# Attention stage of a two-layer decoder step: the next pair's projection issued in twelve stretches of 18 matmuls instead of 24 pieces of 9

## The chip, the cores and the metric

The kernel runs on one core of a Trainium2 chip. The metric is device time in microseconds (us), the median of the runs; of the kernel before there are three, 2842.42, 2842.77 and 2848.19 us.

## The reference

The reference computes one inference step of a two-layer trunk for a prompt of 1024 tokens and 8 samples of 4 tokens each. All of it is float32, with a model width of 1024.

- Layer 0 is a convolution mixer (input projection to 2560 columns, depthwise convolutions, output projection) and a feed-forward block.
- Layer 1 is attention with 16 heads of 64 columns and a feed-forward block. This is the stage of the change.
- A final normalisation follows.

In the attention every query reads keys at distances 0, d, 2d, ... up to a window, for the three branches (128, 1), (512, 4) and (2048, 16). A penalty that grows with the distance is added to each score, a softmax is taken, and the three branches are merged by their softmax sums:

```python
q, k, v = qkv_split(rms_norm(h), w_qkv)             # three projections 1024 -> 1024
s = einsum(q, k) / sqrt(64) - slope * distance       # masked outside the window
p = exp(s - max(s)); o = (p @ v) / sum(p)            # per branch, then merged
y = att @ w_o                                        # output projection, residual add
```

The samples do the same against 2048 cached rows each.

## The kernel before

The stages follow one another: mixer, first feed-forward block, attention, output projection, second feed-forward block. Each engine has its own program, and semaphores tie them together. The change touches TensorE's program of the attention stage alone.

**Pairs.** Attention goes over eight pairs of heads. `pairs` (L405) writes the body as a loop of three rounds with two pairs in each (pairs 0 to 5), and pairs 6 and 7 after the loop. The three branches are merged into one softmax by a bias table, `wt`, so a pair computes 1024 x 1024 causal scores for each of its two heads.

**Steps.** TensorE works a pair off in eight steps, s = 0 to 7. Step s treats the query block b = 7 - s of 128 queries against (b + 1) x 128 keys. Steps 0 to 3 have two chunks of up to 512 keys (`CHUNKS[s] == 2`), steps 4 to 7 have one. In a step TensorE issues, in this order:

1. `scores(s, 1)` (L735), the second chunk of this step's scores, where there is one. It waits until VectorE has read both score banks of the first chunk (`sc_free`).
2. `weigh(s - 1)` (L789), the probabilities of the step before times the values; in step 0 `turn_values` (L799), which transposes the pair's values, in its place. `weigh` waits until VectorE and ScalarE have copied all transposed probabilities out of PSUM (`ta_free`, `tb_free`), and in steps 0 and 4 for ScalarE's copy of the output bank (`o_free`).
3. In step 5 `turn_sample` (L808 to L813), and in steps 0, 1, 3, 5 and 7 a part of the samples' attention, `sample_phase` (L819 to L848).
4. `scores(s + 1, 0)`, the first chunk of the next step; in step 7 that of the next pair.
5. `turn(s, 0)` (L774), transposes of up to four 128 x 128 blocks of the probabilities for each head, and in steps 0 to 3 `turn(s, 4)`, the rest. Head 0 goes to one PSUM bank (`reg`, copied out by VectorE at L1517), head 1 to another (`ob`, copied out by ScalarE at L1040). `turn(s, 4)` waits until the copies of `turn(s, 0)` have left the banks.

Step 7 is followed by two transposes of the samples' result (L879) and `weigh(7)`.

**The pieces.** Between these, TensorE issues the q, k and v projections of the next pair. `filler(n)` (L742, its matmuls are L753) is one of 24 pieces: projection x = n // 8, chunk k = n % 8 of the contraction, 9 matmuls of 352 columns. The pieces go in the order of n; piece 7, 15 and 23 end a projection. Before, step s issues piece 3s after `weigh`, piece 3s + 1 after `sample_phase`, and piece 3s + 2 after `turn(s, 0)`. Pair 7 has no pieces.

**VectorE in a step.** It takes the bias onto the scores and reduces their minimum (`neg_scores`, L1494 and L1499), scales the exponentials (`norm`, L1509 and L1510), copies the first transposed blocks (`turned(s, 0)`, L1517), then does `neg_scores` of the next step's first chunk, and only then `turned(s, 4)`. At a pair's end it writes the next pair's VT (L1476) and the samples' result (L1591). ScalarE does the exponentials (L1033), its half of the copies (L1040), the outputs (L1051) and the rounding of a projection's weights (`qkv_hi`, L388), and GpSimd the remainder of those weights (`qkv_lo`, L393).

Of the kernel before, what the change touches and what calls it, by code (L numbers as in the profile page):

```python
# [109 lines left out]
STEPS = 8  # L110
# [3 lines left out]
PHASE = {0: 0, 1: 1, 3: 2, 5: 3, 7: 4}  # L114
NPH = len(PHASE)
NSF = NPH - 1

T_VROW, T_LO, T_HI, T_SPT, T_SO = 0, {}, {}, None, None
_n = 1
# [58 lines left out]
def build(nc, xT, wstream, par, ident_d, ones_d, stA, stB, stF, kv, wtab, sbias, cache_k, cache_v,  # L178
# [3 lines left out]
    with ExitStack() as ctx:  # L182
# [411 lines left out]
        def _(pe):  # L594
# [133 lines left out]
            def scores(pr, s, c):  # L728

                b, lo = STEPS - 1 - s, 512 * c  # L730
                w = min(512, P * (b + 1) - lo)
                pe.wait_ge(sc_free, pr.n(2 * (CHUNK0[s] + c) + 1, 2 * NCH))
                for hh in range(2):
                    rows = slice(HD * hh, HD * hh + HD)
                    mm = nc.tensor.matmul(S[hh][:, 0:w], QT[pr.par][rows, b * P:(b + 1) * P],  # L735
                                          KT[pr.par][rows, lo:lo + w], start=True, stop=True)
                mm.then_inc(sc_full, 1)

            def pair(pr):
                k_t = KT[pr.par]  # L740

                def filler(n):  # L742

                    if pr.last:
                        return
                    x, k = divmod(n, KD)
                    if k == 0:
                        pe.wait_ge(aw_lo, pr.n(x + 1, 3))
                        pe.wait_ge(d_free, pr.n(x + 3, 3))
                    w = w_sp[:, pr.slot(x)]  # L750
                    for wh, xh in ((0, 0), (0, 1), (1, 0)):
                        for t in range(NT):
                            mm = nc.tensor.matmul(dense[:, t, :], w[:, wh, k * P:(k + 1) * P],  # L753
                                                  xs[:, xh, k, t * TS:(t + 1) * TS],
                                                  start=(k == 0 and wh + xh == 0), stop=(k == KD - 1 and wh == 1))
                    if k == KD - 1:
                        mm.then_inc(d_full, 1)
# [8 lines left out]
                def turn(s, lo):  # L766

                    b = STEPS - 1 - s
                    for hh in range(2):
                        if lo == 0:  # L770
                            pe.wait_ge(p_ok, pr.n(2 * s + hh + 1, 2 * STEPS))
                        t_open(hh, (T_LO if lo == 0 else T_HI)[s])
                        for kb in range(lo, min(b + 1, lo + 4)):
                            mm = nc.tensor.transpose(TP[hh][:, (kb - lo) * P:(kb - lo + 1) * P],  # L774
                                                     neg_s[:, hh, kb * P:(kb + 1) * P], ident[:, :])
                        mm.then_inc((ta_full, tb_full)[hh], 1)

                def weigh(s):

                    b = STEPS - 1 - s  # L780
                    used = T_HI.get(s, T_LO[s]) + 1
                    pe.wait_ge(ta_free, pr.n(used + 1, NTA))
                    pe.wait_ge(tb_free, pr.n(used + 1, NTB))
                    if s in (0, 4):
                        pe.wait_ge(o_free, pr.n(s // 4 + 1, 2))
                    for kb in range(b + 1):
                        for hh in range(2):
                            rows = slice(HD * hh, HD * hh + HD)
                            mm = nc.tensor.matmul(O[rows, (b % 4) * P:(b % 4 + 1) * P], vrow[:, kb, rows],  # L789
                                                  pT[:, hh, kb, :], start=(kb == 0), stop=(kb == b))  # L790
                    mm.then_inc(pv_ok, 1)

                def turn_values():

                    pe.wait_ge(d_free, pr.n(3, 3))
                    for hh in range(2):
                        t_open(hh, T_VROW)
                        for t in range(4):
                            mm = nc.tensor.transpose(TP[hh][:, t * P:(t + 1) * P],  # L799
                                                     VT[:, (4 * hh + t) * P:(4 * hh + t + 1) * P], ident[:, :])  # L800
                        mm.then_inc((ta_full, tb_full)[hh], 1)

                def turn_sample():

                    pe.wait_ge(sp_ok, pr.n(1, 1))
                    t_open(0, T_SPT)
                    for t in range(4):
                        mm = nc.tensor.transpose(TP[0][:, t * P:(t + 1) * P], sps[:, t * P:(t + 1) * P], ident[:, :])  # L808
                    mm.then_inc(ta_full, 1)
                    t_open(1, T_SPT)  # L810
                    for t in range(4, KT_TILES):
                        nc.tensor.transpose(TP[1][:, (t - 4) * P:(t - 3) * P], sps[:, t * P:(t + 1) * P], ident[:, :])
                    nc.tensor.transpose(TP[1][0:NS, 3 * P:4 * P], sps[:, NKEY:NKEYS], ident[:, :]).then_inc(tb_full, 1)  # L813
# [38 lines left out]
                for s in range(STEPS):  # L852
                    if CHUNKS[s] == 2:
                        scores(pr, s, 1)
                    if s == 0:
                        turn_values()
                    else:
                        weigh(s - 1)
                    if s == 5:
                        turn_sample()  # L860
                    filler(3 * s)
                    if s in PHASE:
                        sample_phase(s)
                    filler(3 * s + 1)
                    if s < STEPS - 1:
                        if s in PHASE:
                            pe.wait_ge(ss_free, pr.n(PHASE[s] + 2, NSF))
                        scores(pr, s + 1, 0)
                    elif not pr.last:
                        pe.wait_ge(so_ok, pr.n(1, 1))  # L870
                        scores(Pair(pr.i, pr.c + 1), 0, 0)
                    turn(s, 0)
                    filler(3 * s + 2)
                    if CHUNKS[s] == 2:
                        turn(s, 4)
                pe.wait_ge(so_ok, pr.n(1, 1))
# [6 lines left out]
            pe.wait_ge(d_free, 3)  # L883
            scores(Pair(None, 0), 0, 0)
            pairs(pe, pair)

            pe.wait_ge(ta_free, NTA * NPAIR + 1)
# [342 lines left out]
        def _(dve):  # L1230
# [271 lines left out]
            def pair(pr):  # L1502
# [17 lines left out]
                def sample_scores(c):  # L1520
# [9 lines left out]
                    if c == 1:  # L1530
                        dve.wait_ge(ss_free, pr.n(PHASE[3] + 2, NSF))
                        nc.vector.tensor_tensor(snm[:, 2:3], snm[:, 0:1], snm[:, 1:2], ALU.min).then_inc(sp_neg, 1)

                for s in range(STEPS):
# [28 lines left out]
                    if s == 7:  # L1563
                        dve.wait_ge(ss_full, pr.n(PHASE[7] + 1, NPH))
                        dve.wait_ge(ss_free, pr.n(PHASE[5] + 2, NSF))
                        nc.vector.tensor_tensor(so[:, :, :], S[0][:, 0:256].rearrange("p (x c) -> p x c", c=P),
# [197 lines left out]
```

## Time and profile before

| | us |
|---|---|
| median of the runs | 2842.77 |
| the profiled execution's own time | 2845.18 |
| its span, first to last instruction | 2843.3 |
| PE busy in the span | 2633.9 (93%) |
| attention: pairs 0 to 6, and pair 7 | 566.2, and 75.0 |

The profile shows one execution. PE is TensorE's matmuls, PEld its weight loads, DVE is VectorE, ACT ScalarE, POOL GpSimd. A row of a timeline is a run of instructions of one line: start, time, engine, line, result<-operands, shapes and count, and in brackets how long the engine sat idle before it and what ended that.

### The profile page before, as it was taken

To read this page: it belongs to the slowest core of one execution; us is meant where nothing else is said; L and a number is where in the kernel's file an instruction comes from. 1 tells how busy PE (TensorE), PEld (TensorE's weight loads), DVE (VectorE), ACT (ScalarE), POOL (GpSimd) and SP (SyncE) were. 2 spreads that over 40 slices of the span, in tenths; PEclk is the share of its full clock that TensorE was granted. 3 is DMA by queue.
4 is the path that set the end of the run, shared out by engine and by line. 5 is a ranking of instruction groups with operands and counts; after the bars stand their busy time and mean duration, and the time that the engine had idled before them with its cause. 6 is when DMAs were issued, how large, how long until landed. Compare 5 with 4: busy or idle time off the path is not lost.

```text
span 2843.3 us, 43024 instructions
## 1 busy us (share of the span) xinstructions
PE 2633.9 (93%) x17426; PEld 2480.9 (87%) x17426; DVE 1455.0 (51%) x2044; ACT 616.1 (22%) x876; POOL 779.2 (27%) x432
## 2 busy tenths in 40 slices
PE   6978588999999999989999999969899999999996
PEld 6978588999999999987777777748899999999995
DVE  6999834444444444455655555662344444444444
ACT  4100123111111111133333333332311111111111
POOL 5333323333333333340100010123243333333332
PEclk9988799999999999999999999989999999999998
DMA  5442265544445444642434343323111111111111
GB/s 191 163 147 89 89 81 175 180 174 165 168 160 181 150 176 165 214 167 93 161 120 163 134 163 138 137 104 139 38 45 45 45 45 45 45 45 46 46 47 61
DMA packets 65211, 337.00 MB, mean 119 GB/s; under 512 B 22528, under 2 KB 23424, under 8 KB 58368
## 3 DMA queue, kind: packets, MB, share of 16 engines
q1 hardware_dynamic: 65024, 334.20, 33.9%
q8 instruction: 154, 2.52, 0.4%
q14 instruction: 33, 0.27, 0.0%
HBM read 315.88 MB, written 152.25 MB: 165 GB/s over the span
## 4 chain that ended last, share of the span: by engine, by line
PE 82%; DVE 14%; issue 2%; ACT 1%; POOL 1%; DMA 0%; DVEq 0%; POOLq 0%; SPq 0%; ACTq 0%
PE reg L615 43%; PE reg L631 18%; PE reg L753 9%; DVE g L1291 5%; PE reg L735 3%; PE ob L789 2%; DVE spare L1291 2%; PE reg L774 1%; PE reg L710 1%; PE ob L774 1%; PE reg L842 1%; PE reg L829 1%; POOL acc L1135 1%; DVE rst L1247 0%; DVE nmx L1499 0%
## 5 line engine op out<-in xcount | busy, mean ns | idle before, releaser
L615 PE MATMUL reg<-xs,w_sp 128*128 128x352 f32 x8928 | 1481.1, 327 | 96.8 <-DVE xs L1260 35.5
L615 PEld LDWEIGHTS reg<-xs,w_sp 128*128 128x128 f32 x8928 | 1469.1, 191 | 107.9 <-issue 81.9
L373 POOL TENSOR_TENSOR w_sp<-w_raw,w_sp 128x1024 fp32r<-128x1024 f32 x172 | 428.8, 2493 | 1054.5 <-ACT w_sp L368 1052.8
L631 PE MATMUL reg<-hid,w_sp 128*128 128x352 f32 x3168 | 514.3, 323 | 0.0
L631 PEld LDWEIGHTS reg<-hid,w_sp 128*128 128x128 f32 x3168 | 511.5, 188 | 0.0
L368 ACT ACTIVATE w_sp<-w_raw 128x1024 fp32r<-128x1024 f32 x172 | 182.4, 1060 | 1222.5 <-PE reg L615 816.0
L1271 DVE TENSOR_TENSOR h<-reg,h 128x1056 f32<-128x1056 f32 x192 | 241.4, 1257 | 380.9 <-PE reg L631 235.1
L753 PE MATMUL reg<-xs,w_sp 128*128 128x352 f32 x1512 | 283.4, 335 | 0.0
L1401 DVE TENSOR_TENSOR g<-reg,rst 128x1056 f32<-128x1056 f32 x44 | 55.4, 1259 | 423.9 <-PE reg L615 423.9
L753 PEld LDWEIGHTS reg<-xs,w_sp 128*128 128x128 f32 x1512 | 243.6, 191 | 16.4 <-issue 15.8
L393 POOL TENSOR_TENSOR w_sp<-w_raw,w_sp 128x1024 fp32r<-128x1024 f32 x21 | 49.9, 2374 | 511.1 <-ACT w_sp L388 487.1
L1291 DVE SCALAR_TENSOR_TENSOR g<-g,pt,g 128x1024 f32<-128x1024 f32 x90 | 156.1, 1734 | 2.9
L1186 POOL TENSOR_TENSOR sil<-sil,rst 128x1056 f32<-128x1056 f32 x44 | 90.5, 2058 | 217.2 <-ACT sil L983 217.2
L1435 DVE TENSOR_TENSOR tmp<-reg,sil 128x1056 f32<-128x1056 f32 x44 | 55.3, 1258 | 151.1 <-POOL sil L1186 79.6
L735 PE MATMUL reg<-KT,QT 64*128 64x512 f32 (+3 forms) x384 | 92.7, 560 | 36.8 <-issue 12.3
L983 ACT ACTIVATE sil<-acc 128x1056 f32<-128x1056 f32 x44 | 47.9, 1088 | 342.5 <-DVE acc L1426 342.5
L1517 DVE COPY pT<-reg 128x512 f32<-128x512 f32 (+1 forms) x96 | 53.5, 557 | 130.6 <-PE reg L774 130.1
L1414 DVE SCALAR_TENSOR_TENSOR acc<-g,pt,acc 128x1024 f32<-128x1024 f32 x88 | 113.1, 1285 | 12.0 <-DVE acc L1412 1.5
L1040 ACT ACTIVATE pT<-ob 128x512 f32<-128x512 f32 (+1 forms) x96 | 47.2, 492 | 321.4 <-PE ob L774 321.4
L1033 ACT ACTIVATE neg_s<-neg_s,nmx 128x896 f32<-128x896 f32 (+7 forms) x128 | 98.2, 768 | 67.4 <-DVE nmx L1499 65.5
L1494 DVE CUSTOM_DVE_ANT_0 neg_s<-reg,wt 128x512 f32<-128x512 f32 (+1 forms) x192 | 107.2, 558 | 6.6
L1390 DVE TENSOR_TENSOR hid<-tmp,hid 128x1056 fp32r<-128x1056 f32 x44 | 100.4, 2282 | 2.3 <-ACT hid L986 2.3
(160 smaller groups left out, 1715.3 us busy)
## 6 DMA issues: line engine op xcount, KB each, us to landing
w_raw<-in_wstream SPq DMA_DIRECT2D x193, 512.0 KB, 3.3
out_sk<-in_cache_k SPq DMA_DIRECT2D x16, 4088.0 KB, 16.3
out_sv<-in_cache_v SPq DMA_DIRECT2D x16, 4088.0 KB, 16.7
kvr<-in_kv SPq DMA_DIRECT2D x16, 2048.0 KB, 7.9
kvr<-in_kv SPq DMA_DIRECT2D x16, 1536.0 KB, 6.2
wt<-in_wtab SPq DMA_DIRECT2D x16, 512.0 KB, 5.3
h<-in_xT SPq DMA_DIRECT2D x4, 1056.0 KB, 10.7
h_spill<-h SPq DMA_DIRECT2D x8, 528.0 KB, 2.6
```

The costliest lines, as they stand in the source:

```text
L368: nc.scalar.activation(w_sp[:, u % 3, 0, :], w_raw[:, u % 3, :], ACT.Copy).then_inc(w_hi, 1)
L373: nc.gpsimd.tensor_tensor(w_sp[:, u % 3, 1, :], w_raw[:, u % 3, :], w_sp[:, u % 3, 0, :].bitcast(F32), ALU.subtract).then_inc(w_lo, 1)
L615: mm = nc.tensor.matmul(out[:, t, :], w[:, wh, k * P:(k + 1) * P], xs[:, xh, k, t * TS:(t + 1) * TS], start=(n == 0 and wh + xh == 0), sto ...
L631: mm = nc.tensor.matmul(out[:, t, :], w[:, wh, kk * 512 + m * P:kk * 512 + (m + 1) * P], hid[:, par_g, kk, xh, t * TS:(t + 1) * TS], start ...
L735: mm = nc.tensor.matmul(S[hh][:, 0:w], QT[pr.par][rows, b * P:(b + 1) * P], KT[pr.par][rows, lo:lo + w], start=True, stop=True)
L753: mm = nc.tensor.matmul(dense[:, t, :], w[:, wh, k * P:(k + 1) * P], xs[:, xh, k, t * TS:(t + 1) * TS], start=(k == 0 and wh + xh == 0), s ...
L1033: nc.scalar.activation(neg_s[:, hh, 0:w], neg_s[:, hh, 0:w], ACT.Exp, bias=nmx[:, m, hh:hh + 1], scale=-1.0, accum_out=lsum[:, 0, hh:hh + ...
L1271: nc.vector.tensor_tensor(tok(h[:, m, :]), region(r), tok(h[:, m, :]), ALU.add).then_inc(free, 1)
L1291: chain(nc.vector.scalar_tensor_tensor(out=y, in0=src, scalar=w, in1=y, op0=ALU.mult, op1=ALU.add))
L1390: nc.vector.tensor_tensor(hid[:, g % 2, c, 1, :], tmp[:, :], hid[:, g % 2, c, 0, :].bitcast(F32), ALU.subtract).then_inc(hid_lo, 1)
L1414: chain(nc.vector.scalar_tensor_tensor(out=y, in0=src, scalar=w, in1=y, op0=ALU.mult, op1=ALU.add))
L1494: nc.vector.tensor_tensor_reduce(out=neg_s[:, hh, lo:lo + w], in0=S[hh][:, 0:w], in1=wt[:, hh, t0:t0 + w], scale=-1.0, scalar=3.0e38, op0= ...
```

## The change

A table `PIECES` says which pieces follow `weigh` ("values") and which come ahead of the next scores ("scores"). Odd steps have two pieces at either place, even steps two ahead of the scores alone, and no piece follows `turn(s, 0)` any more. All 24 pieces stay, in the same order.

```diff
+PIECES = {}
+_n = 0
+for _s in range(STEPS):
+    for _where in (("values", "scores") if _s % 2 else ("scores",)):
+        PIECES[_s, _where] = (_n, _n + 1)
+        _n += 2
...
-                    filler(3 * s)
+                    for n in PIECES.get((s, "values"), ()):
+                        filler(n)
                     if s in PHASE:
                         sample_phase(s)
-                    filler(3 * s + 1)
+                    for n in PIECES[s, "scores"]:
+                        filler(n)
...
                     turn(s, 0)
-                    filler(3 * s + 2)
                     if CHUNKS[s] == 2:
                         turn(s, 4)
```

## Rows read from the trace of the kernel before

**Rows 1.** The page: busy time of the engines; shares of the chain that ended last.
```profile
PE 2633.9 (93%) x17426; PEld 2480.9 (87%) x17426; DVE 1455.0 (51%) x2044; ACT 616.1 (22%) x876; POOL 779.2 (27%) x432
PE 82%; DVE 14%; issue 2%; ACT 1%; POOL 1%; DMA 0%; DVEq 0%; POOLq 0%; SPq 0%; ACTq 0%
```

**Rows 2.** Windows, pairs 0 to 6 and pair 7: length, busy times, clock, DMA.
```profile
1290.80:1857.00 566.20, 538.49 (x4640) 423.53 (x4640) 324.28 (x1014) 185.61 (x437) 47.51 (x20) 0.98 0.39 142
1857.00:1932.00 75.00, 50.14 (x430) 31.21 (x428) 49.40 (x130) 28.48 (x59) 19.32 (x8) 0.79 0.24 86
```

**Rows 3.** The chain in pair 4, steps 1 and 2: start, us, what.
```profile
1633.08 1.65 PE reg L753 x9
...
1640.32 1.45 PE reg L753 x9
...
1644.76 3.10 PE reg L753 x18
```

**Rows 4.** Timeline of pair 4, from `turn(2, 0)` to `weigh(2)`.
```profile
1648.86 0.66 PE L774 MATMUL reg<-ident,neg_s 128*128 128x128 f32 x4
...
1649.55 0.69 DVE L1517 COPY pT<-reg 128x512 f32<-128x512 f32 x1 [0.39 <-PE reg L774]
...
1651.87 0.49 PE L735 MATMUL reg<-KT,QT 64*128 64x128 f32 x4
...
1652.30 1.53 PE L789 MATMUL ob<-pT,vrow 128*64 128x128 f32 x24
```

**Rows 5.** The same timeline, `turn(s, 0)` and `weigh(s)` of steps 0 and 3.
```profile
1626.92 0.66 PE L774 MATMUL reg<-ident,neg_s 128*128 128x128 f32 x4
...
1631.12 1.97 PE L789 MATMUL ob<-pT,vrow 128*64 128x128 f32 x32
...
1659.76 0.66 PE L774 MATMUL reg<-ident,neg_s 128*128 128x128 f32 x4
...
1663.05 1.31 PE L789 MATMUL ob<-pT,vrow 128*64 128x128 f32 x20 [0.52 <-DVE pT L1517]
```

**Rows 6.** The same timeline, steps 4 and 5.
```profile
1668.25 0.66 PE L774 MATMUL reg<-ident,neg_s 128*128 128x128 f32 x4
...
1669.87 0.59 ACT L1051 ACTIVATE att<-ob 128x512 f32 x1
...
1670.71 1.09 PE L789 MATMUL ob<-pT,vrow 128*64 128x128 f32 x16
...
1678.37 0.55 PE L774 MATMUL reg<-ident,neg_s 128*128 128x128 f32 x3
...
1680.64 0.88 PE L789 MATMUL ob<-pT,vrow 128*64 128x128 f32 x12
```

**Rows 7.** Timeline of pair 7, which has no pieces, step 5.
```profile
1917.91 0.55 PE L774 MATMUL reg<-ident,neg_s 128*128 128x128 f32 x3
...
1919.46 0.88 PE L789 MATMUL ob<-pT,vrow 128*64 128x128 f32 x12 [0.67 <-ACT pT L1040]
```

**Rows 8.** Timeline from pair 4 into pair 5, inside a round.
```profile
1693.18 1.13 PE L735 MATMUL reg<-KT,QT 64*128 64x512 f32 x4
...
1697.63 1.11 DVE L1591 COPY att<-reg 64x16 f32 x4
...
1698.47 2.37 POOL L393 TENSOR_TENSOR w_sp<-w_raw,w_sp 128x1024 fp32r<-128x1024 f32 x1 [15.30 <-ACT w_sp L388]
1698.80 0.66 PE L799 MATMUL reg<-ident,VT 128*128 128x128 f32 x4 [1.01 <-DVE att L1591]
...
1699.74 1.11 DVE L1499 TENSOR_TENSOR nmx<-nmx 128x1 f32<-128x1 f32 x1
...
1704.57 1.13 PE L735 MATMUL reg<-KT,QT 64*128 64x512 f32 x4 [1.65 <-DVE vnew L1545]
```

**Rows 9.** Timeline from pair 3 into pair 4, across the loop's turn.
```profile
1611.07 0.44 PE L789 MATMUL ob<-pT,vrow 128*64 128x128 f32 x4
...
1617.97 2.08 PE L735 MATMUL reg<-KT,QT 64*128 64x512 f32 x4 [6.46 <-issue]
```

## The prediction

> **What bounds the kernel now.** I read the page first. TensorE is busy 93% of the span and carries 82% of the chain that ended last [rows 1]: work taken from it, or a hole put into it, moves the end. The change lies in the attention, so the windows of that stage come next. Pairs 0 to 6 take 566.20 us with TensorE busy for 538.49 (95%), VectorE for 324.28 (57%) and ScalarE for 185.61 (33%), at a mean granted clock of 0.98 [rows 2]. TensorE is the bound there on the whole, but 57% of VectorE is a chain of short operations, each waiting for TensorE or holding it up. So the question is what the pieces cover. Pair 7 shows it, since it has none: 75.00 us with TensorE busy for 50.14, clock 0.79 [rows 2]. Last came the timeline of one pair on all engines, pair 4, with every wait and how near to one each place without a wait is. Distances below are in us from t, the start of `turn(s, 0)` of the step.
>
> **What is moved.** No instruction is added or removed, no DMA, and no piece passes a wait of SyncE or GpSimd in a new order: pieces 7 and 15, on which the projections' read-outs and weight roundings of steps 2 and 5 hang, are issued at the place they had. Eight of the 24 pieces of a pair leave the place behind `turn(s, 0)`, one in each step. One more leaves the place between `turn_values` and the small transpose of step 0, for the end of the same step. By count, steps 1, 3, 5 and 7 had two pieces between `weigh` and the next `turn` and now have four; steps 0, 2, 4 and 6 keep two.
>
> **What a moved piece costs where it goes.** A stretch of 9 ahead of other matmuls takes 1.65 us, one of 18 takes 3.10 [rows 3]. A piece appended to another costs 3.10 - 1.65 = 1.45 us. In the odd steps TensorE runs through from `weigh` to the next `turn` without a wait, so this is all on the path: 8 x 1.45 = 11.6 us a pair.
>
> **What it gives back where it left.** Between transposes the piece took 1.45 [rows 3]. If nothing waited there, the change would be even, give or take the 0.1 us by which 1.65 exceeds half of 3.10. What matters is how soon `weigh(s)` may start once the piece is gone.
>
> *Step 2.* Head 0's transposes start at t = 1648.86. VectorE's copy of them starts at t + 0.69; then come both `neg_scores` of the next chunk, and TensorE's `scores(3, 1)` waits for these until 1651.87, t + 3.01. `weigh(2)` follows at 1652.30, t + 3.44 [rows 4]. Nothing in this chain depends on the piece: it runs beside it. Without the piece TensorE waits for the copy ahead of `turn(2, 4)` and for VectorE ahead of `scores(3, 1)`, and `weigh(2)` stays at t + 3.44. Given back: 0.
>
> *Step 3.* `weigh(3)` stands at 1663.05 - 1659.76 = t + 3.29 and has already waited 0.52 us for VectorE's copy [rows 5]. Given back: 0.
>
> *Step 0.* `weigh(0)` stands at 1631.12 - 1626.92 = t + 4.20 [rows 5]. The chain of step 2 lets `scores(1, 1)` start at t + 3.01; it has three blocks of keys, about 0.85 us, where the one with a single block takes 1652.30 - 1651.87 = 0.43 [rows 4]. `weigh(0)` comes to t + 3.86. Given back: 0.34. Step 1, with two blocks, lies between steps 0 and 2; I take 0.12.
>
> *Step 4.* `weigh(4)` stands at 1670.71 - 1668.25 = t + 2.46. It also needs the output bank, which ScalarE has copied at 1669.87 + 0.59 - 1668.25 = t + 2.21 [rows 6], so it can start at about t + 2.30. Given back: 0.16.
>
> *Steps 5 and 6.* `weigh(5)` stands at 1680.64 - 1678.37 = t + 2.27 [rows 6]. In pair 7 the same step without its piece has 1919.46 - 1917.91 = 1.55, of which 0.67 is the wait for ScalarE's copy [rows 7]. Given back: 0.72. Step 6 has a block less to copy; I take 0.80.
>
> Together 0.34 + 0.12 + 0 + 0 + 0.16 + 0.72 + 0.80 = 2.14 us a pair, for seven pieces. The bounds for any one of them are 0 (VectorE's chain holds the whole place) and 1.45 (nothing waits). Steps 0 to 4 lie at the lower end by rows of their own; for steps 5 and 6 the row is pair 7's.
>
> *Step 7 and the pair's end.* Let X be the start of the next pair's first scores, 1693.18. VectorE's chain from there (next scores, VT, the four copies that end at 1697.63 + 1.11 = X + 5.56) sets `turn_values` at X + 5.62, after a wait of 1.01 us [rows 8]. It does not hang on the piece, which now lies ahead of X; it only widens the wait. But `weigh(7)` comes about 1.05 us sooner after X, so ScalarE's output copy and GpSimd's weight operation behind it do too. GpSimd's now runs from X + 5.29 to X + 7.66 and holds VectorE's small L1499, which starts at X + 6.56, for 1.11 us [rows 8]. It will end near X + 6.65; of the 1.11 I take 0.9 to go, and the scores' minima come that much earlier. After them the 18 matmuls (3.10) must run where one piece is now under way, so step 0's `scores(1, 0)` comes at about X + 10.84 instead of 1704.57 - 1693.18 = X + 11.39: 0.55 given back. This holds at four pair ends (0, 2, 4, 5). At 1 and 3 the loop turns, and TensorE starts again 6.46 us after it has stopped [rows 9]. It stops about 0.95 earlier after X, and the cold stretch of 18 in the next step 0 loses some 0.2: 0.75 given back. At the end of pair 6, the last with pieces, GpSimd's operation hangs on VectorE's copies and I take 0; the first pair's step 0 loses 0.2.
>
> One thing could spoil this: VectorE's four copies from PSUM now run under GpSimd's operation. The last of them overlapped it before (1698.47 lies inside 1697.63 + 1.11), and the four took no longer than 0.28 each [rows 8], so I take no loss; the other bound, all of them held until GpSimd is done, is 2.1 us at each of four pair ends, 8.5 us.
>
> **The sum.** 7 x (11.6 - 2.14) = 66.2; pair ends -4 x 0.55 - 2 x 0.75 = -3.7; the first step 0.2. That is +62.7 us. On the profiled execution's own 2845.18 us it makes 2907.9. That execution lies 2.4 us above the median of the runs shown, so on their 2842.77 it makes 2905.5, the predicted time. The cover lost is 8.9 us a pair, in holes of 0.7 to 1.5 us.
>
> **The rivals.**
>
> *The clock falls in the holes.* The granted clock means 0.98 in pairs 0 to 6 and 0.79 in pair 7 [rows 2], where TensorE is busy two thirds of the time. The new holes are short, at most about 1.5 us, with stretches of 3.1 us between them. The longest thin place is a pair's end: from X + 1.4 to X + 7.5 TensorE would have some 2.7 us of work. If the clock drops to its lower level there, the 18 matmuls behind take 6.2 instead of 3.1, and something of the next step too: 3 to 4 us at four pair ends, 12 to 16 in all, time 2917 to 2922. If it swung everywhere as in pair 7, the busy time would grow by 0.98/0.79 - 1 = 24%, 130 us, time near 3035. The Trainium skill ("TensorE: Matmul & The Clock Gate", section "A second HAM failure mode: psum-queue depth-cycling") tells of a kernel whose short idles between groups of matmuls made the clock swing between its levels; by that rule the second of these would come. Against it: step 3 waits 0.52 us [rows 5] and the pair ends 1.01 and 1.65 us [rows 8] at a mean of 0.98. 14% for the pair ends, 3% for everywhere.
>
> *The pieces are cheaper in long stretches and the holes shallower.* If every one of the nine stretches saved (21 separate ones before, 12 after) gives 0.1 us and each hole is 0.15 shallower than worked out, it is 7 x (0.9 + 1.2) = 15 less: 2891. For it speaks 1.65 against half of 3.10 [rows 3]; against it, that a piece between transposes took 1.45 already. 8%.
>
> *VectorE's chain paces the steps, not TensorE.* Then the matmuls are fill, and it is indifferent where they stand; what is left is GpSimd's earlier end, 4 x 0.95 us, and the saved stretches, 7 x 0.9: 2833, faster. It decides this way if the odd steps had holes of 2.9 us between `weigh` and `turn` for the moved pieces to fill. TensorE's 95% busy [rows 2] leaves 27.7 us of idle in the seven pairs, most of it at pair ends (6.46, 1.01, 1.65 [rows 8, 9]), so there is no room. 2%.
>
> *No measurable difference.* That needs the work to be even and every wait as before, against rows 4, 5 and 7. 2%.
>
> **How the numbers follow.** The forecast has 71%, with its own range 2896 to 2916. The range for 8 in 10 reaches to the shallower holes and the clock at the pair ends: 2892 to 2921. A difference of 0.2% (5.7 us) is about what a measurement of this kernel can tell from no change. Slower by more than that are the forecast, both forms of the clock and the shallow holes: 96%. Within 0.2%: 2%. Faster: 2%.
>
> **What the profile after would show.** Right, if in pairs 0 to 6 `weigh(2)` and `weigh(3)` still start 3.4 and 3.3 us after their `turn(s, 0)`, now with waits for VectorE ahead of `turn(s, 4)` and the scores; if `weigh(5)` starts at t + 1.55; if `turn_values` still stands at X + 5.6 behind a wait of 2 us or more; and if L1499's long wait at the pair ends is gone. The busy time of L753 should stay within 5 us of what it is, and the window of pairs 0 to 6 grow to about 629 us. Wrong, if the steps 0 to 3 take less than 3 us from `turn` to `weigh`, if TensorE had holes in the odd steps after all, or if the granted clock in pairs 0 to 6 lies below 0.95.

## The result and the profile after

The changed kernel takes 2907.91 us (median of four runs, 2905.36 to 2910.81) where the kernel before takes 2842.86 (four runs, 2842.42 to 2848.19). The ratio is 1.0225, with a 95% interval of 1.0207 to 1.0242: slower by 65 us. The forecast was 2905.5, in a range of 2892 to 2921.

The page of the profile after, the lines that answer to [rows 1]; its profiled execution took 2910.81 us with a span of 2908.9:

```profile
PE 2649.2 (91%) x17426; PEld 2484.0 (85%) x17426; DVE 1444.6 (50%) x2044; ACT 615.7 (21%) x876; POOL 780.5 (27%) x432
PE 80%; DVE 14%; issue 3%; ACT 1%; POOL 1%; DMA 0%; DVEq 0%; POOLq 0%; SPq 0%; ACTq 0%
```

The instruction counts are the same; TensorE's share of the chain is 2 points less. The growth is in one stage. The first window below is of the kernel after, from pair 0's `turn_values` to pair 7's; the second is the same stretch of the kernel before (columns as in [rows 2]):

```profile
1296.10:1924.00 627.90, 554.74 (x4630) 429.38 (x4629) 318.66 (x1009) 183.99 (x436) 47.52 (x20) 0.97 0.35 128
```

```profile
1292.90:1856.00 563.10, 535.45 (x4630) 422.12 (x4629) 323.37 (x1009) 184.61 (x436) 47.51 (x20) 0.98 0.39 142
```

The seven pairs with pieces take 64.8 us more, which is the whole difference of the medians. TensorE's idle time in them rises from 27.7 to 73.2 us. The other 19.3 us stand as busy time: some 6 are the clock's falls (below), and the rest are places whose recorded idle is less than the piece took (in step 2 below, 1.15 us of waits for a piece of 1.45). I did not split it further.

**Steps 0 to 3.** The timeline of the kernel after, pair 5, from `turn(2, 0)` to `weigh(2)`, answers to [rows 4]:

```profile
1780.41 0.66 PE L781 MATMUL reg<-ident,neg_s 128*128 128x128 f32 x4
...
1781.11 0.69 DVE L1525 COPY pT<-reg 128x512 f32<-128x512 f32 x1 [0.39 <-PE reg L781]
...
1781.85 0.44 PE L781 MATMUL reg<-ident,neg_s 128*128 128x128 f32 x2 [0.35 <-DVE pT L1525]
...
1783.42 0.49 PE L742 MATMUL reg<-KT,QT 64*128 64x128 f32 x4 [0.80 <-DVE nmx L1502]
...
1783.85 1.53 PE L796 MATMUL ob<-pT,vrow 128*64 128x128 f32 x24
```

The scores start at 1783.42 - 1780.41 = t + 3.01 and `weigh(2)` at t + 3.44, both to the hundredth where they were before. Where a piece stood there are now two waits, 0.35 and 0.80 us. VectorE's chain set the end of this place all along; the piece ran beside it.

**Steps 3, 4 and 5**, `turn(s, 0)` and `weigh(s)`, pair 5 for step 3 and pair 4 for the others, answering to [rows 5 to 7]:

```profile
1794.21 0.66 PE L781 MATMUL reg<-ident,neg_s 128*128 128x128 f32 x4
...
1797.49 1.31 PE L796 MATMUL ob<-pT,vrow 128*64 128x128 f32 x20 [1.18 <-DVE pT L1525]
```

```profile
1715.75 0.66 PE L781 MATMUL reg<-ident,neg_s 128*128 128x128 f32 x4
...
1718.01 1.09 PE L796 MATMUL ob<-pT,vrow 128*64 128x128 f32 x16 [1.17 <-ACT att L1059]
...
1728.58 0.55 PE L781 MATMUL reg<-ident,neg_s 128*128 128x128 f32 x3
...
1730.03 0.88 PE L796 MATMUL ob<-pT,vrow 128*64 128x128 f32 x12 [0.58 <-ACT pT L1048]
```

The distances are 3.28, 2.26 and 1.45 us, before they were 3.29, 2.46 and 2.27. The bracket names the engine that now holds TensorE: VectorE's copy in step 3, ScalarE's output copy in step 4, ScalarE's copy of the transposes in step 5.

**A pair's end**, from pair 4 into pair 5, X = 1744.57, answering to [rows 8]:

```profile
1744.57 1.13 PE L742 MATMUL reg<-KT,QT 64*128 64x512 f32 x4
...
1748.90 2.35 POOL L400 TENSOR_TENSOR w_sp<-w_raw,w_sp 128x1024 fp32r<-128x1024 f32 x1 [15.50 <-ACT w_sp L395]
1749.03 1.11 DVE L1599 COPY att<-reg 64x16 f32 x4
...
1750.19 0.66 PE L806 MATMUL reg<-ident,VT 128*128 128x128 f32 x4 [1.07 <-DVE att L1599]
...
1751.13 0.16 DVE L1507 TENSOR_TENSOR nmx<-nmx 128x1 f32<-128x1 f32 x1
```

`turn_values` stands at X + 5.62, as before. GpSimd's operation starts at X + 4.33 instead of X + 5.29, and VectorE's small L1507 (L1499 before) takes 0.16 us instead of 1.11. VectorE's four copies under GpSimd's operation take 1.11 us, as they did outside it. The Trainium skill ("SBUF — State Buffer", section "Who interferes with whom") says that a VectorE instruction with two inputs in SBUF contends with a GpSimd instruction that reads SBUF, and one with at most one such input outside the two-port modes does not. The trace agrees: the copies read PSUM and were not held, and L1499, whose inputs are both in SBUF, took more than its 0.16 us only where it fell under GpSimd's operation, 1.11 us here.

**The clock.** Three pairs of the seven show a fall of TensorE's granted clock that the forecast did not have in this place. Windows of the kernel after from the last transposes of step 3 in pair 4 on, and from `turn_values` of pair 1 on; the eighth number, behind POOL's busy time, is the granted clock, of which 0.50 is the lower level, 1.2 GHz:

```profile
1707.00:1710.00 3.00, 1.63 (x20) 1.26 (x22) 1.88 (x9) 2.58 (x7) 0.00 (x0) 0.99 0.93 378
1710.00:1714.00 4.00, 4.00 (x21) 3.67 (x18) 2.02 (x6) 0.62 (x2) 0.00 (x0) 0.58 0.28 112
...
1386.00:1389.00 3.00, 3.00 (x14) 2.94 (x14) 2.86 (x10) 2.09 (x3) 0.83 (x1) 0.50 0.95 299
```

TensorE was busy for 1.63 of 3 us, then ran at the lower level through most of a stretch of 18 matmuls. From `weigh(3)` to the next `turn` pairs 0, 3 and 4 take 6.75, 6.78 and 6.72 us, the others 5.2: 4.6 us in all.

### The profile page after: what moved, and what is told of

Same layout as the page of the kernel before. It is cut to its first block, busy times and chain, and to the rows that moved or that the text cites. A ratio compares the mean times of both kernels' runs of the same rounds, so it can differ in the third digit from the quotient of the medians.

```text
span 2908.9 us, 43024 instructions
## 1 busy us (share of the span) xinstructions
PE 2649.2 (91%) x17426; PEld 2484.0 (85%) x17426; DVE 1444.6 (50%) x2044; ACT 615.7 (21%) x876; POOL 780.5 (27%) x432
## 4 chain that ended last, share of the span: by engine, by line
PE 80%; DVE 14%; issue 3%; ACT 1%; POOL 1%; DMA 0%; DVEq 0%; POOLq 0%; SPq 0%; ACTq 0%
PE reg L622 42%; PE reg L638 17%; PE reg L760 9%; DVE g L1299 5%; PE reg L742 3%; PE ob L796 2%; DVE spare L1299 2%; PE reg L717 1%; PE reg L781 1%; DVE neg_s L1502 1%; PE reg L849 1%; PE ob L781 1%; PE reg L836 1%; POOL acc L1143 1%; DVE rst L1255 0%
## 5 line engine op out<-in xcount | busy, mean ns | idle before, releaser
L760 PE MATMUL reg<-xs,w_sp 128*128 128x352 f32 x1512 | 271.0, 333 | 0.0
L760 PEld LDWEIGHTS reg<-xs,w_sp 128*128 128x128 f32 x1512 | 247.2, 192 | 16.8 <-issue 16.3
L796 PE MATMUL ob<-pT,vrow 128*64 128x128 f32 x1152 | 81.8, 289 | 27.3 <-ACT att L1059 9.6
```

## The experiments

The kernels share a form of the code in which a table gives for each step how many pieces stand behind `weigh`, ahead of the scores, and behind `turn(s, 0)`. The table is called `COUNTS` here; in the kernels its eight entries are written in place of the name.

```diff
+for _s, _c in enumerate(COUNTS):     # before: (1, 1, 1) in every step
+    for _where, _k in zip(("values", "scores", "turned"), _c):
+        PIECES[_s, _where] = tuple(range(_n, _n + _k))
+        _n += _k
```

Beside the device time each has the time from pair 0's `turn_values` to pair 7's in its trace ("the pairs"), which leaves out what differs elsewhere. It is 563.1 us before and 627.9 after.

### The change in four parts

Because six pieces are used up in every two steps in both kernels, the change splits cleanly.

```diff
-COUNTS = [(1, 1, 1)] * 8
+COUNTS[0], COUNTS[1] = (0, 2, 0), (2, 2, 0)     # new_01; new_23, new_45, new_67 likewise
```

> Steps 0 and 1 of each pair as in the changed kernel, steps 2 to 7 as before. Theory (VectorE's chain from turn to weigh covers the piece that left, and the piece is paid in full where it went): two pieces appended, 2 x 1.46 = 2.92 us a pair, given back 0.34 + 0.15 in the two weighs; 7 x 2.43 = +17 us. Rival (each piece costs the same wherever it stands, the 65 us come from a disturbance such as the clock): near 0 to +3 us. Rival (holes cost evenly, an eighth of the loss per piece): +16 us, which this run alone doesn't tell from the theory; the four runs together do.

> Steps 2 and 3 of each pair as in the changed kernel, the others as before. Theory: 2.92 us a pair, nothing given back, 7 x 2.91 = +20 us, and if it is the hole ahead of weigh(3) that lets the clock fall, 2 us more for each pair in which it does, some +24 to +26 us. Rival (an even share per piece): +16 us. Rival (the clock falls because of the whole round's lower activity, not this hole): +20 us and no fall in the trace.

> Steps 4 and 5 of each pair as in the changed kernel, the others as before. Theory: 2.92 - 0.20 - 0.82 = 1.90 us a pair, +13 us, without a fall of the clock. Rival (an even share per piece): +16 us.

> Steps 6 and 7 of each pair as in the changed kernel, the others as before. Theory: 2.92 us a pair, 0.9 given back at weigh(6) and about 0.95 at the pair's end, where GpSimd's operation ends sooner: some 1.1 us a pair, +7 to +8 us. Rival (an even share per piece): +16 us.

| | expected | device time | ratio, 95% interval | the pairs |
|---|---|---|---|---|
| steps 0, 1 | +17 | 2861.69 (+19.3) | 1.0068, 1.0052 to 1.0085 | +15.5 |
| steps 2, 3 | +20, or +24 to 26 | 2861.96 (+19.6) | 1.0071, 1.0055 to 1.0088 | +18.7 |
| steps 4, 5 | +13 | 2857.94 (+15.6) | 1.0056, 1.0039 to 1.0073 | +13.3 |
| steps 6, 7 | +7 to 8 | 2850.30 (+7.9) | 1.0027, 1.0016 to 1.0037 | +9.6 |

The four device times sum to +62.4 against 65 for the whole, the pairs to +57.1 against 64.8. Of that last difference, 7.7 us, 4.6 are the clock's falls behind `weigh(3)`, which only the whole shows, and some 3 are the loop turns and the first steps behind them, which vary from trace to trace. The device times alone tell only steps 6 and 7 from an even share of 16 us. The traces tell all four: in `new_23` `weigh(2)` and `weigh(3)` start at t + 3.43 and t + 3.29 (before 3.44 and 3.29) while the place between `weigh(2)` and `turn(3)` grows from 7.46 to 10.36 us; in `new_67` `weigh(6)` comes at t + 1.13 instead of 2.02. Two of `new_67`'s pair ends show the fall of the clock that the rival named: it is granted at 0.50 behind `turn_values` of pairs 3 and 6 (1540.5 to 1543.5 and 1786.5 to 1789.5 us), some 0.8 us each, and so the pairs take 9.6 us more where 7 to 8 were expected. A piece is worth what its old place gives back, and steps 2 and 3 give back nothing.

### Seven pieces left out

The same seven pieces (2, 5, 8, 11, 14, 17 and 20) are left out of both kernels, so a part of the projections is not computed. Where piece 8 is left out, piece 9 opens the sum in its place.

```diff
+LEFT_OUT = (2, 5, 8, 11, 14, 17, 20)
...
+                    if n in LEFT_OUT:
+                        return
```

> The kernel before with seven of the 24 pieces of a pair left out, 2, 5, 8, 11, 14, 17 and 20, which stand behind turn(s, 0) of steps 0 to 6 (so a part of the projections' sum is not computed). Theory: they ran beside VectorE's and ScalarE's chain, and leaving them out gives 2.4 us a pair, 17 us in all: about 2826 us, up to 2836 if the clock now falls in step 3. Rival (TensorE is the bound everywhere in the pairs): 7 x 7 x 1.45 = 71 us less, 2772 us.

> The changed kernel with the same seven pieces left out, which there all stand in the odd steps between weigh and turn; the computation is the same as in the run before this one. Theory: they are on the path there, 71 us less than the changed kernel, about 2837 us. Rival (the holes, not the places of the pieces, set the time, and the odd steps have slack too): 17 us less, about 2890 us.

By device time both expectations missed: `old_less7` takes 2851.98 us, slower than the kernel with all its pieces (1.0029, 1.0018 to 1.0039), and `new_less7` 2858.42 (1.0051, 1.0032 to 1.0071). The traces part this into two things. The windows of the pairs, first of `old_less7`, then of `new_less7`:

```profile
1290.80:1845.00 554.20, 481.25 (x4196) 356.93 (x4197) 322.67 (x1012) 184.49 (x436) 47.66 (x20) 0.98 0.40 145
```

```profile
1290.80:1849.00 558.20, 483.83 (x4180) 357.98 (x4178) 315.95 (x1002) 182.92 (x433) 48.89 (x21) 0.97 0.40 143
```

From `turn_values` to `turn_values` the pairs take 552.2 and 559.7 us: 10.9 less than before, and 68.2 less than after. In `old_less7` four pairs show the fall of the clock behind `weigh(3)`, in `new_less7` six, 1.5 us each (and three in the changed kernel). Without the falls the pieces left out are worth 17 us behind `turn` and 73 us between `weigh` and `turn`, against 17 and 71 of the theory. The same 49 pieces cost a quarter of their time in one place and all of it in the other; and leaving work out opened the hole in which the clock falls.

By device time the two kernels lose more behind the pairs, where the program is the same. From pair 7's `turn_values` to the end the kernel before takes 987.3 us, these take 1011.6 and 1005.5. It comes at the turns of the second feed-forward block's loop. The same turn in `old_less7`, then in the kernel before:

```profile
2220.09 10.14 PE L624 MATMUL reg<-xs,w_sp 128*128 128x352 f32 x48 [4.07 <-POOL w_sp L382]
```

```profile
2226.88 13.36 PE L615 MATMUL reg<-xs,w_sp 128*128 128x352 f32 x81 [0.74 <-issue]
```

TensorE idles 4.07 us instead of 0.74, and its first matmuls then take 0.21 us each instead of 0.16: the granted clock is 0.50 from 2218.1 to 2224.8 us, where it is 1.00 around the turn of the kernel before. Over the loop's four turns the idles make 16.6 us instead of 3.5 and the matmuls behind them 9.7 us more, together 22.8 of the 24.3. The releaser named is GpSimd's operation on a unit's weights, but it can't be that: in the kernel before the same operation starts 0.44 us after TensorE has gone on, at 2227.32. What differs in the code is that TensorE's program ahead of this loop is shorter. That the place of the loop's code sets the time of its turn would fit; it was not tried by itself, and the cause stays open.

### The changed kernel but for one piece

```diff
-COUNTS[3] = (2, 2, 0)
+COUNTS[3] = (2, 1, 1)
```

> The changed kernel with piece 11 back behind turn(3, 0), all else as changed. Theory: weigh(3) starts as late as before, the piece runs beside its wait for VectorE, and 7 x 1.46 = 10 us go; if the clock's falls hang on the hole ahead of weigh(3), they go too, 2 us each in some three pairs, 16 us in all, about 2892 us. Rival (the falls come from the pairs' lower activity in general): 10 us, 2898 us, and falls in step 3 or elsewhere as before.

It takes 2894.08 us (1.0181, 1.0162 to 1.0200), 13.8 less than the changed kernel; expected were 16 with the falls gone and 10 with them. The pairs take 611.2 us, 16.7 less. `weigh(3)` starts at t + 3.28 to 3.30 in pairs 0 to 5, as with and without the piece. No pair shows a fall behind it (5.16 to 5.20 us to the next `turn`). The device time lies between the two expectations; the theory is borne out by the trace.

### The clock's falls once more

> new_23 once more, for another trace. In its first one the clock never fell in steps 3 and 4, in the changed kernel it fell in three pairs of seven behind the same hole. If the fall is a matter of chance at that hole, some pairs show it now, 1.5 us each; if it hangs on what the rest of the pair does, none.

The second trace of the same kernel (2862.71 us, the pairs 586.9) shows the fall in pairs 0, 1 and 2, and not in pairs 3 to 6; the first (the pairs 581.8) showed none. From pair 0 of the second (`weigh(3)` and the stretch behind it, which takes 3.1 us at the full clock):

```profile
1337.47 2.40 PE L797 MATMUL ob<-pT,vrow 128*64 128x128 f32 x20 [1.18 <-DVE pT L1528]
1339.81 3.57 PE L761 MATMUL reg<-xs,w_sp 128*128 128x352 f32 x18
```

So with this hole a fall comes in some pairs and executions and not in others. Over the traces with it (the changed kernel, `new_23` twice, and the two with seven pieces left out) it came in 16 of 35 pairs (3, 0, 3, 4 and 6); in the traces of the kernels with the piece in the hole in none. The hole is not the only place for it: in this trace the clock also fell in step 0 of pair 1 (0.50 from 1382 to 1385 us), ahead of `weigh(0)`, 1.6 us, in a step that has its pieces where the kernel before has them. The changed kernel's runs spread over 5.5 us. More or fewer falls would make that, but the kernel before spreads over 5.8, so it shows nothing.

### Three pieces in step 0

```diff
+COUNTS[0] = (1, 2, 1)
+COUNTS[2] = (0, 1, 1)
```

> The kernel before with three pieces instead of two ahead of scores(1, 0) in step 0, and one less in step 2 ahead of scores(3, 0). In five pairs step 0 waits 1.6 us there for VectorE at the pair's end within a round. Theory: the piece fits into that wait, and step 2 has room to lose it: 5 x 1.45 = 7 us less, about 2836 us. Rival (step 2's turn then waits for its probabilities, which are done only some 2 us ahead of it, or the cold start behind a loop's turn makes the third piece dear in the other pairs): no gain, 2841 to 2845 us.

It takes 2837.29 us (0.9984, 0.9973 to 0.9994), 5.8 less, and the pairs 555.0, 8.1 less. Pair 5, step 0:

```profile
1694.90 3.15 PE L761 MATMUL reg<-xs,w_sp 128*128 128x352 f32 x18
1698.27 1.13 PE L743 MATMUL reg<-KT,QT 64*128 64x512 f32 x4 [0.22 <-DVE vnew L1556]
```

The wait of 1.65 us [rows 8] has become 0.22 at the same distance from `turn_values`, and step 2 is 1.46 shorter. In the two pairs behind a loop's turn there is no such wait, and the third piece costs 1.5 and 0.9 us, as the rival had it. The theory holds for the other five.

### Two pieces behind `turn(3, 0)`

```diff
+COUNTS[3] = (1, 1, 2)
+COUNTS[4] = (0, 1, 1)     # and three_in_step0
```

> three_in_step0, and in every pair two pieces instead of one behind turn(3, 0), taken from the two ahead of scores(5, 0) in step 4. weigh(3) waits 0.52 us for VectorE with one piece. Theory: the second piece fills that wait and step 4, whose probabilities are ready some 2 us ahead, can lose one: 7 x 0.52 = 3.6 us less than three_in_step0, about 2834 us. Rival (a second piece only lengthens step 3 and step 4 waits for its probabilities instead): as three_in_step0, 2837 us, or up to 5 us more.

A miss: 2836.68 us (0.9976, 0.9966 to 0.9986), not told from `three_in_step0`. The timeline of pair 5:

```profile
1732.47 0.66 PE L782 MATMUL reg<-ident,neg_s 128*128 128x128 f32 x4
...
1733.32 3.14 PE L761 MATMUL reg<-xs,w_sp 128*128 128x352 f32 x18
1736.29 0.27 PE L782 MATMUL reg<-ident,neg_s 128*128 128x128 f32 x1
...
1737.04 1.31 PE L797 MATMUL ob<-pT,vrow 128*64 128x128 f32 x20 [0.37 <-ACT pT L1051]
```

`weigh(3)` starts at t + 4.57, 1.28 later than before, against 1.46 saved in step 4. The two pieces run past VectorE's chain, but they stand ahead of `turn(3, 4)`, whose own transposes must still be copied out: a wait of 0.37 for ScalarE comes in the place of the 0.52 for VectorE. By this a piece would have to stand behind that turn to fill the hole; this was not tried.

### The loop written out

```diff
-            with eng.Fori(0, NPAIR // 2 - 1) as i:
-                body(Pair(i, 0))
-                body(Pair(i, 1))
-            body(Pair(None, NPAIR - 2))
-            body(Pair(None, NPAIR - 1))
+            for c in range(NPAIR):
+                body(Pair(None, c))
```

The tests `pr.i is not None`, which choose a load or a weight rounding, are turned into `pr.c < NPAIR - 2`. `flat_pairs` has the pieces of the kernel before, `flat_three_two` those of `three_and_two`.

> The kernel before with the eight pairs written out instead of a loop of three rounds; pieces where they were. Theory: the two turns of the loop, each an idle of about 6 us and a cold start of 1 us on TensorE, are no part of the work, so the pairs get 12 to 14 us shorter, 2829 to 2831 us; what VectorE's chain asks at a pair's end (2.7 us of waits) stays. Rival (TensorE waits for its instructions wherever a long stretch of new code comes, and written out the pairs all are new code): no gain, or a loss of some us in each pair.

> flat_pairs with the pieces of three_and_two. Theory: the gains add, since they lie in different holes: 7 pair ends of 1.45 (six with a third piece that fits), 3.6 in step 3 and 12 to 14 for the loop, about 2820 us. Rival (the code's place changes the turning of other loops, as in the two kernels with seven pieces left out, whose second feed-forward block took 18 to 24 us more): 2835 to 2845 us with the pairs' window still 25 us shorter.

`flat_pairs` takes 2831.69 us (0.9952, 0.9937 to 0.9968) and `flat_three_two` 2819.48 (0.9917, 0.9903 to 0.9930), 23.8 us less than the kernel before. The pairs take 552.3 and 540.0, 10.8 and 23.1 less. `flat_three_two`, from pair 1 into pair 2, where the loop turned in [rows 9]:

```profile
1442.21 0.44 PE L794 MATMUL ob<-pT,vrow 128*64 128x128 f32 x4
1442.58 1.13 PE L740 MATMUL reg<-KT,QT 64*128 64x512 f32 x4
...
1444.40 0.63 PE L804 MATMUL reg<-ident,VT 128*128 128x128 f32 x4 [0.69 <-DVE att L1599]
```

The 6 us idle is gone and nothing has come in its place. Every pair but the first takes 77.20 us, at a granted clock of 1.00; in `three_and_two`, with the loop, they took 76.96 to 83.21. No wait for new code is to be seen in the written-out pairs. The pairs of `flat_pairs` came 1 to 3 us short of the 12 to 14: one of them lost 1.6 us in step 0, ahead of `weigh(0)`. The granted clock fell to 0.50 there (1381.4 to 1384.4 us), behind a wait of 1.86 us for VectorE, in a kernel with every piece in its old place.

`flat_three_two` met its 2820 us, but not by the terms of its expectation: of the 3.6 us for step 3 nothing came, as in `three_and_two` (`weigh(3)` stands at t + 4.66 instead of 3.22, and step 4 is 1.45 shorter). The 12.3 us by which its pairs are shorter than those of `flat_pairs` are the third piece in step 0, 1.48 us a pair, and the 1.6 us of that fall.

## Why the prediction held, and which of its steps missed

- **Cost of a moved piece.** Forecast 11.6 us a pair, for eight pieces. Measured, from `weigh` to the next `turn` in the four odd steps: 2.92, 2.89, 2.91 and 2.89, together 11.61.
- **Steps 2 and 3 give back nothing.** Measured 0.00 to 0.02. `new_23` shows it by itself.
- **Steps 0 and 1.** Forecast 0.34 and 0.12, measured 0.34 and 0.14.
- **Step 4.** Forecast 0.16, measured 0.20, behind ScalarE's output copy as said.
- **Steps 5 and 6.** Forecast 0.72 and 0.80, measured 0.82 and 0.90. Pair 7's row was 0.1 too slow a model; the steps together give back 2.41 instead of 2.14, 1.9 us over seven pairs. This term was mis-sized.
- **Pair end within a round.** Forecast 0.55, measured 0.95 in pairs 5 and 6. The term was mis-sized by a misread wait: step 0's small transpose needs only the first head's score bank back, not both. The 18 matmuls start 1.06 us after `turn_values`, at 1751.25, end in time, and the whole 0.95 from GpSimd's earlier end comes through: TensorE still waits 0.64 us for VectorE. In pairs 1 and 3 only 0.20 and 0.14 came, since the clock stood at its lower level there (0.50 in the window above for pair 1); the rival had this place right, at about 0.8 us instead of 3 to 4. The four ends together give 2.2 us, which is the forecast's 4 x 0.55, by luck: two at 0.95 and two cut by a fall.
- **The loop's turns.** From X to `turn_values` 11.39 and 12.02 became 10.70 and 10.84: 0.69 and 1.18, with 0.95 forecast. The 0.2 that the next step 0 was to lose did not come; it is 0.45 and 0.03 shorter. Together 2.3 where the forecast had 1.5.
- **The wait at `turn_values`.** Forecast to be 2 us or more, measured 1.07 (1.01 before). `weigh(7)` comes 0.97 us sooner, but TensorE then waits 0.28 us ahead of the samples' transposes and 0.84 ahead of `scores(0, 1)`, which hang on VectorE too. The place of `turn_values`, X + 5.62, was right; which instruction waits was wrong.
- **The busy time of the pieces.** L753 was to stay within 5 us of its 283.4; it fell to 271.0 (L760), although the clock's falls add to it. From start to start the pieces take what was forecast, as the cost above shows; but the recorded end of a stretch lies behind the start of the next row, and there are 63 stretches fewer to be counted so.
- **The clock.** The forecast had no fall in its sum and set the danger at the pair ends. Five came, the dearest three behind `weigh(3)`, a place not named. They cost some 4.6 us there and 1.5 at the pair ends. This is the term that the sum lacked. The Trainium skill ("TensorE: Matmul & The Clock Gate", section "A second HAM failure mode: psum-queue depth-cycling") tells of short idles making the clock swing; the trace agrees in kind, but the mean only went from 0.98 to 0.97, far from a swing throughout.

The balance of the trace: 7 x (11.61 - 2.41) = 64.4; first steps of the pairs -2.3, loop turns -1.9, falls behind `weigh(3)` +4.6; together 64.8, as the windows have it. Against the forecast's 62.7 the steps gave back 1.9 more, the pair ends, loop turns and first steps 0.7 more (4.2 instead of 3.5), and the falls, 4.6, were missing. The closeness of the total owes something to these errors having opposite signs. What the runs show firmly is the mechanism.

## What to carry to other kernels

Fill work interleaved with a chain of other engines is priced by place: ask for each piece when the next instruction behind it could start without it. Where another engine's chain sets that time, the piece is free, and gathering it into a longer stretch elsewhere costs all of it; the way to gain is the reverse, to take a piece from a place without waits and put it into a hole that is at least as long, behind the last instruction whose result is still to be copied. And look at the holes that no piece can fill: here writing out two loop turns of 6 us on TensorE gained 11.6 us, and the best placing that was tried alone 6.6. The condition on the last copy is read from `three_and_two` alone; no run filled that hole.

## What the runs showed of the hardware that was not expected

- The granted clock fell to 0.50 behind a place with single idles of no more than 0.35 and 1.18 us and TensorE busy for 1.63 of 3 us, in 16 of 35 pairs with this hole, and differently in two executions of one kernel. It also fell in step 0 of one pair of `new_23`'s second trace and of one pair of `flat_pairs`, behind waits of 1.67 and 1.86 us; most pairs with such a wait show no fall.
- A loop's turn on TensorE cost 0.74 us idle in the second feed-forward block of the kernel before, and 4.07 in the same loop of a kernel whose program is shorter ahead of it, with the clock at 0.50 behind it; in the loop of pairs it cost 5.8 to 6.5.
- With the pairs written out, the four copies of the samples' result take 0.78 us, as in pair 7, instead of 1.11, and `turn_values` waits 0.69 instead of 1.01. A single copy takes 0.15 to 0.18 us in both; it is the time between them that is longer. In the loop their address depends on the round, which may be the reason; no run tried it by itself.
